# The order of the moving columns in the dense products of two gated up stages

## The edit

In `gu0` and `gu1` the moving operand and the output of each matmul are given as a pattern of three dimensions: the 256 columns are seen as two halves of 128 tokens, and a piece of 32 columns (`gu0`) or 4 columns (`gu1`) is taken from each half in turn. Operand and output have the same order, so each sum goes to the place where it was before. The `ff1` stage, which shares the function `up_tiles`, keeps its order.

```diff
+        PIECE = {"ff1": None, "gu0": 32, "gu1": 4}
...
+            def in_order(ap, piece):
+
+                return ap.rearrange("p (h g e) -> p g h e", h=2, e=piece)
+
-            def feature_tile(n, o, xh, xl, kc0=0, start=True, stop=True, norm=None, ready=None, between=None):
+            def feature_tile(n, o, xh, xl, kc0=0, start=True, stop=True, norm=None, ready=None, between=None, piece=None):
...
                 wh, wl = tile_view(w_hi, n), tile_view(w_lo, n)
+                if piece is not None:
+                    o = in_order(o, piece)
                 for k in range(kc):
...
-                    mm = mm3(o, wh[:, k, :], wl[:, k, :], xh[:, kc0 + k, :], xl[:, kc0 + k, :],
-                             start and k == 0, stop and k == kc - 1)
+                    xs = [xh[:, kc0 + k, :], xl[:, kc0 + k, :]]
+                    if piece is not None:
+                        xs = [in_order(a, piece) for a in xs]
+                    mm = mm3(o, wh[:, k, :], wl[:, k, :], *xs, start and k == 0, stop and k == kc - 1)
                 return mm
...
-                    feature_tile(n0 + j, half(j % 2), hh, hl, norm=variance_of,
+                    feature_tile(n0 + j, half(j % 2), hh, hl, norm=variance_of, piece=PIECE[name],
                                  between=None if variance_of is None else lambda: main_variance(variance_of)).then_inc(tiles_done, 1)
```

## The computation

```python
D_MODEL = 1024
SEQ = 256
D_FF_2 = -(-(8 * D_MODEL) // (3 * 256)) * 256     # 2816

def swiglu(h, w_gu, w_down):
    gate, up = jnp.split(h @ w_gu, 2, axis=-1)
    return (jax.nn.silu(gate) * up) @ w_down

def second_block(x, ...):
    h = x
    for layer in range(DEPTH_2):                  # 2 layers
        ...                                       # attention mixer
        h = h + swiglu(rms_norm(h, ffn_norm[layer]), ffn_w_gu[layer], ffn_w_down[layer])
    return rms_norm(h, final_norm)
```

## Where the time went without the edit

| | before |
|---|---|
| measured time | 977.13 us |
| span of the profiled execution | 975.6 us |
| TensorE matmuls busy | 960.9 us (98%), 8118 instructions |
| TensorE weight loads busy | 937.1 us (96%) |
| VectorE busy | 685.0 us (70%) |
| ScalarE busy | 554.9 us (57%) |
| GpSimd busy | 180.1 us (18%) |
| chain that ended last | PE 90%, DVE 5%, ACT 4% |

### One profiled run, no edit

The page is one execution under the profiler, slowest core; times in us unless marked ns, Lnnn a source line. Parts: engine busy times, 40 slices in busy tenths (PEclk is TensorE's granted clock), DMA queues, the critical chain, the costliest instruction groups (busy, mean ns, idle before and its releaser), DMA issues.

```text
span 975.6 us, 21821 instructions
## 1 busy us (share of the span) xinstructions
PE 960.9 (98%) x8118; PEld 937.1 (96%) x8118; DVE 685.0 (70%) x1302; ACT 554.9 (57%) x1059; POOL 180.1 (18%) x214
## 2 busy tenths in 40 slices
PE   8999999999999999999999999999999999999997
PEld 8899999999999999999999999999989999999885
DVE  6799758787765556888767766577687867667543
ACT  6576765566663435777454454457784754454442
POOL 8000000633434443000111221220200011211000
PEclk9999999999999999999999999999999999999999
DMA  9835424545566557525676658673163466673651
GB/s 277 210 104 174 130 87 155 193 155 191 177 196 210 194 173 193 153 77 141 188 198 176 192 160 234 198 183 121 48 208 92 131 189 179 194 193 115 208 182 56
DMA packets 206192, 161.80 MB, mean 166 GB/s; under 512 B 8703, under 2 KB 193636, under 8 KB 206118
## 3 DMA queue, kind: packets, MB, share of 16 engines
q1 hardware_dynamic: 202816, 153.83, 52.2%
q0 software_dynamic: 2880, 6.59, 3.5%
q10 hardware_dynamic: 422, 0.37, 0.1%
HBM read 158.67 MB, written 2.10 MB: 165 GB/s over the span
## 4 chain that ended last, share of the span: by engine, by line
PE 90%; DVE 5%; ACT 4%; issue 1%; DMA 1%; DVEq 0%; SPq 0%; ACTq 0%
PE bank L668 25%; PE bank L670 25%; PE bank L669 25%; PE bank L988 4%; PE bank L976 2%; DVE w_lo L2062 2%; ACT work L1619 1%; ACT w_hi L1421 1%; PE bank L960 1%; PE bank L961 1%; PE bank L963 1%; PE bank L782 1%; DVE work L2278 1%; DMA work<-x_in 1%; ACT big L1633 1%
## 5 line engine op out<-in xcount | busy, mean ns | idle before, releaser
L2062 DVE TENSOR_TENSOR w_lo<-raw,w_hi 128x1024 fp32r<-128x1024 f32 (+2 forms) x302 | 358.5, 1192 | 176.6 <-ACT w_hi L1421 174.1
L668 PE MATMUL bank<-hh,w_hi 128*128 128x256 f32 x1360 | 384.1, 282 | 0.7 <-ACT work L1582 0.4
L670 PE MATMUL bank<-hh,w_lo 128*128 128x256 f32 x1360 | 380.7, 280 | 0.0
L669 PE MATMUL bank<-hl,w_hi 128*128 128x256 f32 x1360 | 380.5, 280 | 0.0
L1421 ACT ACTIVATE w_hi<-raw 128x1024 fp32r<-128x1024 f32 (+2 forms) x302 | 302.7, 1020 | 121.8 <-PE bank L670 120.4
L668 PEld LDWEIGHTS bank<-hh,w_hi 128*128 128x128 f32 x1360 | 256.2, 188 | 1.8 <-issue 1.2
L669 PEld LDWEIGHTS bank<-hl,w_hi 128*128 128x128 f32 x1360 | 256.2, 188 | 0.2
L670 PEld LDWEIGHTS bank<-hh,w_lo 128*128 128x128 f32 x1360 | 256.0, 188 | 0.0
L3020 POOL TENSOR_TENSOR hidl<-work,hidh 128x256 f32 (+1 forms) x76 | 82.3, 1082 | 339.4 <-ACT hidh L1731 339.4
L668 PE MATMUL bank<-hidh,w_hi 128*128 128x256 f32 x496 | 139.0, 280 | 0.0
L669 PE MATMUL bank<-hidl,w_hi 128*128 128x256 f32 x496 | 138.6, 279 | 0.0
(11 more groups left out here) (358 smaller groups left out, 1300.4 us busy)
## 6 DMA issues: line engine op xcount, KB each, us to landing
raw<-ffn_w_gu_in SPq DMA_DIRECT2D x88, 512.0 KB, 4.9
raw<-w_ff_in SPq DMA_DIRECT2D x64, 512.0 KB, 4.4
raw<-w_in_in SPq DMA_DIRECT2D x24, 512.0 KB, 6.1
raw<-ffn_w_down_in SPq DMA_DIRECT2D x44, 256.0 KB, 3.4
raw<-b_w_in_in SPq DMA_DIRECT2D x14, 512.0 KB, 6.7
raw<-ffn_w_down_in SPq DMA_DIRECT2D x16, 384.0 KB, 4.2
raw<-a_w_qkv_in SPq DMA_DIRECT2D x10, 512.0 KB, 4.6
raw<-ffn_w_down_in SPq DMA_DIRECT2D x16, 320.0 KB, 3.4
```

Source lines behind the costliest of these rows:

```text
L668: pe.matmul(o, ah, bh, start=start, stop=False)
L669: pe.matmul(o, ah, bl, start=False, stop=False)
L670: return pe.matmul(o, al, bh, start=False, stop=stop)
L2062: dve.tensor_tensor(tile_view(w_lo, n), raw_view(n), tile_view(w_hi, n).bitcast(F32), ALU.subtract)\
```

## Expected

The prediction took TensorE to bound the two gated up stages and summed 977.1 + 0 = 977.1 us, as only the column order changed. It forecast 977.3 us, 8 times in 10 between 975.5 and 990.

## Measured

New time over old: 1.0133, so slower.

The kernel went from 977.13 to 990.21 us (989.63 to 990.80, 2 runs): a ratio of 1.0133, 95% interval 1.0114 to 1.0151. It is 13.1 us slower, and lies 0.2 us above the predicted range.

The account below looks back on a forecast made before the run.

Parts of the forecast that it names:

- What bounds the stages: In both gated up stages: TensorE sets the end, busy 119.00 of 119.00 us at granted clock 1.00, chain share 90%.
- 0.117 us from one matmul to the next: In both gated up stages: one of 1,056 matmuls starts every 0.117 us, about 123 us a stage.
- Nothing added, removed or moved, hence a price of zero: Matmuls of both gated up stages: same instructions, bytes and waits, only another column order, so 0 us on 977.1.
- neither the read of the columns nor the write of the sums is paced by contiguous length: Condition for both gated up stages' matmuls, under which the forecast sum 977.1 + 0 us holds.
- Costs nothing that I can read from these rows: Both gated up stages: other orders of the same columns were entered as 0 us.
- the two cases that it had thought of: Whole kernel: no price, 977.1 us, or one column's time for each jump, 1,011 us; slower by over 2% got 0.22.
- The rival, one column's time for each jump: Gated up matmuls: about 0.45 ns a jump, 4 us in the first stage, 31 in the second; over 2% slower: 0.22.
- The output side: PSUM writes in both gated up stages: non-contiguous patterns said to slow matmuls; 16-byte runs fill whole 8-byte lines, so less likely.

## Looking back

### Why the prediction was wrong

**The main cause.** The change made the kernel 13.1 us slower (977.13 to 990.21) because TensorE takes its 256 moving columns more slowly when they are read from two halves in turn. A matmul of the first gated up stage, with pieces of 32 columns, starts 118.67 ns after the one before it in place of 116.67; one of the second, with pieces of 4, after 126.67 ns. With 1,056 matmuls a stage that is 2.1 and 10.6 us. With the read alone in pieces the kernel took 990.7 us and showed the same two distances; with the write alone in pieces it took 977.5 against 977.9 us, and the distances were those of the kernel before.

**What bounds the stages: right.** TensorE sets the end there, with no idle time and at the full granted clock. So each nanosecond on a matmul reached the kernel's time: 12.7 us by the distances, 12.2 us by the two traces' spans. The prediction's 0.117 us from one matmul to the next can't be read from its timeline rows, which show 0.12; its windows (119.00 us for 1,018 to 1,022 matmuls) give it, and the starts themselves 116.67 ns.

**Nothing added, removed or moved, hence a price of zero: wrong, and the step that failed.** Instructions, bytes, waits and the place of every result were the same, and the prediction took the time of a matmul to follow from the number of its columns. It said itself that the sum held only if neither the read of the columns nor the write of the sums is paced by contiguous length; the read is paced by its order, though not by the length of its runs alone. No row could bear out the zero: all matmuls of these stages before the change read in one order. They priced the plain order, and the sum used it for another. "Costs nothing that I can read from these rows" was a gap in the evidence and entered the sum as a zero, where the runs showed 2.0 and 10.0 ns a matmul. The actual loss, 1.3%, was between the two cases that it had thought of, no price and 34 us. It fell within 2%, to which the prediction gave 76%, but by luck: that chance was given for a price of nothing.

**The rival, one column's time for each jump: right in its direction, wrong in its size and form.** It gave 4 and 31 us (3.8 and 30.4 before rounding), 34 in all. The stages lost 2.1 and 10.6 us, 0.25 ns for each of 8 runs and 0.16 ns for each of 64, where a column's time is 0.46 ns (116.67 / 256). And the price is not a fixed sum for each jump: where all even pieces were read first and then all odd ones, 64 runs of 4 cost 1.1 ns a matmul and 8 runs of 32 cost 3.3; from four quarters, 256 bytes apart, 64 runs cost 16.7 ns, from eight eighths 10.3.

**The output side: nothing there.** The prediction named the write of the sums as a possible price. By the Trainium skill, PSUM — Partial Sum Buffer, Specifications (TRN2), any pattern there that isn't contiguous slows matmuls significantly. With only the write in pieces of 32 and of 4 columns the ratio was 0.9998 (0.9989 to 1.0008) and both stages kept 116.67 ns. For these two patterns, runs of 128 and of 16 bytes, the measurement decides against that sentence; shorter runs were not tried.

**The input side has no line that explains it.** The Trainium skill, SBUF — State Buffer, Specifications (TRN2), gives lines of 16 bytes there, of which two accesses each are needed for full bandwidth. Pieces of 4 columns, if they start where such a line does, have four accesses of 4 bytes a line and as many lines as the plain order, and still cost 10.0 ns. The rule does not foresee this price.

**What was ruled out, and what stays open.** It is not the stage's traffic: with the sizes exchanged between the stages the two distances changed places to the hundredth of a nanosecond. It does not go with the amount of weights loaded meanwhile: with a quarter of the weight columns the pieces of 4 still cost 8.5 ns over the plain order of the same run, where a quarter of 10.0 is 2.5. Each matmul kept one load, so a price for each load, whatever its size, is not ruled out. What sets the price among read orders stays open. The series for 64 pieces of 4, 1.1, 10.3, 16.7 and 10.0 ns for steps that skip 16 bytes or go 128, 256 and 512 bytes, follows neither the number of jumps nor the distance, and its 1.1 ns may be no price of the order: plain stretches of 117.78 ns occur in the kernel before too. In the last three the number of places that take turns (8, 4, 2) changed with the distance, and no run holds one of the two fixed.

### What to carry to other kernels

Where TensorE is the bound, keep the 256 moving columns in one contiguous run, and put a wanted permutation on the output side: runs of 16 bytes from two halves were free there (116.67 ns), while on the read side runs of 16 bytes cost up to 14% of a matmul's pace (133.33 against 116.67 ns). When an engine is busy for the whole of a window, busy time says nothing of a slowdown; count the instructions in the window, or take the distance between their starts over some hundred of them. And when a change alters a pattern of which the trace has no example, its price is unknown and not zero: give the range the room for it.

### What the runs showed of the hardware that was not expected

The plain order itself does not run evenly. Start distances of neighbouring matmuls in the kernel before go through a repeating series, for instance

```
118 120 112 117 117 120 113 117 ns
```

and the mean over 800 is 116.67 ns. That is 280 periods of the 2.4 GHz level for 256 columns and not 256. In the last stage, with 512 columns, the mean is 233.3 ns, twice as much, so the surplus goes with the columns and not with the instruction. With pieces of 4 from two halves the distances became even: 126 or 127 ns for each of 800 matmuls, while VectorE was busy for 63% of the time, ScalarE for 48%, and the DMA share was 0.61.

The plain order also has more than one pace. In the run with the sizes exchanged, the down stage that follows `gu0` reads in plain order, and 400 of its matmuls had a mean distance of 117.78 ns where the kernel before had 116.67. It looks like a state that the pieces left behind, and the down stage did the same behind the pieces of 4 from four quarters (117.78 ns), but not behind the pieces of 32 (116.67 ns). Yet the kernel before, which reads nothing in pieces, has this pace too: 180 neighbouring matmuls at the end of the first layer's down stage, from 352.1 us on, start 117.78 ns apart, where the first 140 of that stage start 116.67 ns apart. So pieces are not needed for it. The same 117.78 ns stood in `gu1` when the even and then the odd pieces of 4 were read, so the 1.1 ns found there may be no price of that order at all. What chooses between the two paces stays open.
